# Middle tiles of a hybrid decoder layer in another order: one state unit per stage, pooled chunks ahead of outputs, half-width values, two-part rotations

## The diff under test

**Order on TensorE and VectorE.** State unit 0 runs whole while TensorE makes the pool chunks, which move ahead of the outputs; unit 1 is spread over the output stage, unit 2 stands in the gate stage. y_out of unit 0 goes to pS instead of pX. Window sums 0 and 1 stand in the gate stage, window sum 2 and its gate behind the next tile's front stage. The first two x transposes of the next tile stand ahead of the last gate chunk, and the next tile's x loads ahead of the stores on SyncE. GLU has two banks (pX and pB) and temporaries for two units.

**Memory.** A new batch's transposes, keys and values stand among the gate chunks of the tile before.

**Half-width values.** The values are stored 64 wide; eight matmuls of 64 output partitions (four with the values, four with ones) go to the two partition halves, so that the denominators lie as the values do: den_inverse is one Ln and one Exp, att_scale one operation.

**Two-part rotations.** The cosine and sine tables lie in one tile; rotate_in has two double-width and two single operations (six before), rotate_out two double-width ones and four others (eight before).

**Engines.** pool_gate and att_gate move from GpSimd to VectorE. The rstd of an output row is Ln and Exp on ScalarE; that of x is one power on GpSimd (epsilon enters as a 1025th element of the squared row). GpSimd keeps these powers, ssm_gate, the halo moves and the residual DMAs.

**Last tile.** Its first two output rows run in two parts among the GLUs, in four banks; x is loaded once more into the place of w_in after the last gate, and VectorE adds it (last_add) instead of the accumulating DMA.

The diff, cut to what sets the order and the costs:

```diff
                 e.wait_ge(pvmm.sem, pvmm.at(n, u))
                 if u > 0:
-                    e.wait_ge(ya.sem, ya.at(n, u - 1, 1))
-                e.activation(out=ld.v(np_=64), in_=pX.v([[1, 512]], p0=64, np_=64), func=AF.Ln).then_inc(den.sem, 1)
-                e.activation(out=ld.v(p0=64, np_=64), in_=pX.v([[1, 512]], off=512, np_=64),
-                             func=AF.Ln).then_inc(den.sem, 1)
-                e.wait_ge(den.sem, den.at(n, u, 1))
+                    e.wait_ge(ya.sem, ya.at(n, u - 1))
+                else:
+                    e.wait_ge(fr_sq.sem, fr_sq.at("x", n, 7))
+                e.activation(out=ld.v(), in_=pX.v([[1, 512]], off=512), func=AF.Ln).then_inc(den.sem, 1)
+                e.wait_ge(den.sem, den.at(n, u, 0))
                 e.activation(out=ld.v(), in_=ld.v(), func=AF.Exp, scale=-1.0).then_inc(den.sem, 1)
...
+            def out_rstd(n, j):
+                o = 4 * (j % 2)
+                e.wait_ge(o_sq.sem, o_sq.at(n, j))
+                e.activation(out=st_out.v([[1, 1]], off=o + 1), in_=st_out.v([[1, 1]], off=o), func=AF.Ln,
+                             scale=1.0 / D, bias=small.v([[1, 1]], off=22)).then_inc(o_ln.sem, 1)
+                e.wait_ge(o_ln.sem, o_ln.at(n, j))
+                e.activation(out=st_out.v([[1, 1]], off=o + 2), in_=st_out.v([[1, 1]], off=o + 1), func=AF.Exp,
+                             scale=-0.5).then_inc(o_r.sem, 1)
...
+            def rotate_in(n, c, part):
+                g2 = [[516, 2], [129, 4], [1, 128]]
+                xx = pX.v([[512, 2], [128, 4], [1, 128]])
+                a, b = TT.v([[129, 4], [1, 128]], off=1), TT.v([[129, 4], [1, 128]], off=517)
+                if part == 0:
+                    e.wait_ge(xmm.sem, xmm.at(n, c))
+                    if c > 0:
+                        e.wait_ge(rout.sem, rout.at(n, c - 1, 5))
+                    cs = csT.v([[1548, 2], [129, 4], [1, 128]], off=516 * c + 1)
+                    e.tensor_tensor(out=TT.v(g2, off=1), in0=xx, in1=cs, op=ALU.mult).then_inc(rin.sem, 1)
+                    e.wait_ge(rin.sem, rin.at(n, c, 0))
+                    e.tensor_tensor(out=GR.v([[129, 4], [1, 128]], off=1), in0=a, in1=b,
+                                    op=ALU.add).then_inc(rin.sem, 1)
+                    sc = csT.v([[-1548, 2], [129, 4], [1, 128]], off=1548 + 516 * c + 1)
+                    e.wait_ge(rin.sem, rin.at(n, c, 1))
+                    e.tensor_tensor(out=TT.v(g2, off=1), in0=xx, in1=sc, op=ALU.mult).then_inc(rin.sem, 1)
+                else:
+                    e.wait_ge(rin.sem, rin.at(n, c, 2))
+                    e.tensor_tensor(out=b, in0=b, in1=a, op=ALU.subtract).then_inc(rin.sem, 1)
...
+            def last_add(j):
+                k = (8 * N - 8 + j) % 3
+                e.wait_ge(x_last[j].sem, 16)
+                e.wait_ge(o_n.sem, o_n.at(N - 1, j))
+                e.tensor_tensor(out=on[k].v(), in0=on[k].v(), in1=xl.v([[1, 1024]], off=1024 * j),
+                                op=ALU.add).then_inc(o_x.sem, 1)
...
-                    out_row(n - 1, j)
                     residual(n - 1, j)
-                att_gate(n, 0)
-                pool_gate(n, 0)
-                att_gate(n, 1)
-                pool_gate(n, 1)
                 if n + 1 < N:
                     ahead(n)
...
-                for hh in range(2):
-                    for mc in range(2):
-                        ins = e.matmul(pX.v([[1, 512]], off=512 * hh),
-                                       lhsT=Vv.v([[1, 128]], off=((2 * a + hh) * 2 + mc) * 128),
-                                       rhs=PT.v([[1, 512]], off=(mc * 2 + hh) * 512), start=mc == 0, stop=mc == 1)
...
+                for mc in range(2):
+                    for part in range(2):
+                        for hh in range(2):
+                            w = ones.v() if part else Vv.v([[1, 64]], off=mc * 256 + a * 128 + 64 * hh)
+                            ins = e.matmul(pX.v([[1, 512]], off=512 * part, p0=64 * hh, np_=64), lhsT=w,
+                                           rhs=PT.v([[1, 512]], off=(mc * 2 + hh) * 512), start=mc == 0,
+                                           stop=mc == 1)
...
+            def gate_phase(n):
+                new = n + 1 < N and tiles[n + 1][1] == 0
+                y_out(n, 0)
+                gate_chunk(n, 0)
+                y_out(n, 1)
+                gate_chunk(n, 1)
+                y_transpose(n, 0)
+                y_transpose(n, 1)
+                state_in(n, 2)
+                gate_chunk(n, 2)
+                if new:
+                    memory_transposes(tiles[n + 1][0])
+                gate_chunk(n, 3)
+                if new:
+                    memory_kv(tiles[n + 1][0])
+                gate_chunk(n, 4)
+                y_out(n, 2)
+                gate_chunk(n, 5)
+                y_transpose(n, 2)
+                gate_chunk(n, 6)
+                if n + 1 < N:
+                    transposes(("x", n + 1, 0))
+                    transposes(("x", n + 1, 1))
+                gate_chunk(n, 7)
...
                 state_in(n, 0)
+                for k in range(3):
+                    pool_chunk(n, k, 0)
+                    pool_chunk(n, k, 1)
                 if n == 1:
                     e.wait_ge(wo_ld.sem, wo_ld.at(7))
                     e.wait_ge(wo_scaled.sem, wo_scaled.at(2))
                 for u in U:
                     out_half(n - 1, 2 * u, 0)
-                    if u == 2:
-                        state_in(n, 1)
                     scores(n, u, 0)
                     out_half(n - 1, 2 * u, 1)
+                    if u == 1:
+                        state_in(n, 1)
                     scores(n, u, 1)
                     out_half(n - 1, 2 * u + 1, 0)
+                    out_half(n - 1, 2 * u + 1, 1)
                     values(n, u)
-                    out_half(n - 1, 2 * u + 1, 1)
...
+            glu(N - 1, 0)
+            glu(N - 1, 1)
+            early, late_ = (0, 1, 2, 6, 7), (3, 4, 5)
+            out_half(N - 1, 0, 0, early)
+            out_half(N - 1, 0, 1, early)
+            glu(N - 1, 2)
+            out_half(N - 1, 1, 0, early)
+            out_half(N - 1, 1, 1, early)
```

744 lines of the change are left out of this document (358 added, 386 removed).

## The computation

```python
h = rmsnorm(x, g_pre)
proj = h @ w_in                                   # 1024 -> 2048
val, gate = proj[..., :1024], proj[..., 1024:]
y_pool = pool_mixer(val[..., :384])               # causal means over 2, 4, 8, 16 tokens, minus identity
y_ssm = s5_mixer(val[..., 384:768])               # complex diagonal state space, gelu, GLU
y_att = memory_attention(val[..., 768:], mem)     # 4 heads of 64 into 256 memory tokens of the batch
y = concat([y_pool, y_ssm, y_att]) * silu(gate)
x = x + rmsnorm(y @ w_out, g_post)
```

## The kernel as it stood

| | |
|---|---|
| time, median of 3 runs | 1266.43 us (1265.23 to 1266.84) |
| profiled execution, span of the slowest core | 1261.0 us |
| spans of the eight cores | 1256.9 to 1261.0 us |
| TensorE, VectorE, ScalarE, GpSimd busy | 1001.9, 791.4, 634.2, 409.2 us |
| tile 2: front, query, output, pool and gate stage | 25.5, 8.9, 48.0, 51.5 us |
| from the last gate chunk to the end | 74.6 us |

### Its profile

The page is one execution under the profiler, slowest core; times in us unless marked ns, Lnnn a source line. Parts: engine busy times, 40 slices in busy tenths (PEclk is TensorE's granted clock), DMA queues, the critical chain, the costliest instruction groups (busy, mean ns, idle before and its releaser), DMA issues.

```text
span 1261.0 us, 18387 instructions; the slowest of 8 cores (1256.9 to 1261.0 us)
## 1 busy us (share of the span) xinstructions
PE 1001.9 (79%) x6056; PEld 499.3 (40%) x6056; DVE 791.4 (63%) x995; ACT 634.2 (50%) x850; POOL 409.2 (32%) x535
## 2 busy tenths in 40 slices
PE   2366859797989879878889788987898889979772
PEld 2344414443454334533454244433453344424331
DVE  4566539656855678467954786467855596477521
ACT  4433368564365545555565536553655437543421
POOL 3730104413252216322542226221632235221331
PEclk9568779898999999999999999998999899998997
DMA  7452500226330570147031642066123722162037
GB/s 216 145 134 68 86 0 1 84 51 161 107 101 18 136 182 30 56 90 192 37 117 27 158 135 81 4 153 165 34 85 79 164 76 84 37 162 70 0 81 187
DMA packets 34909, 119.52 MB, mean 95 GB/s; under 512 B 4160, under 2 KB 5888, under 8 KB 34816
## 3 DMA queue, kind: packets, MB, share of 16 engines
q0 software_dynamic: 11952, 37.30, 17.9%
q1 hardware_dynamic: 20560, 72.65, 16.7%
q10 hardware_dynamic: 2304, 8.39, 2.2%
HBM read 88.50 MB, written 33.55 MB: 97 GB/s over the span
## 4 chain that ended last, share of the span: by engine, by line
PE 36%; DVE 30%; issue 14%; ACT 9%; POOL 6%; DMA 4%; DVEq 1%; SPq 0%; POOLq 0%; ACTq 0%
PE ps_all L1269 13%; DVE late L762 5%; PE ps_all L1263 5%; PE ps_all L1438 4%; PE ps_all L1248 4%; DVE late L761 4%; DVE SA L795 3%; DVE yaT L784 3%; DVE late L795 3%; DVE late L764 2%; DVE late L774 2%; POOL late L1096 2%; PE ps_all L1237 2%; PE ps_all L1392 1%; ACT hb L427 1%
## 5 line engine op out<-in xcount | busy, mean ns | idle before, releaser
L1269 PE MATMUL ps_all<-hT,wi 128*128 128x512 bf16 x1664 | 389.9, 392 | 1.7 <-ACT wi L359 1.6
L1438 PE MATMUL ps_all<-late,Gt 128*128 128x512 bf16 x1024 | 247.2, 389 | 22.4 <-DVE late L774 18.9
L1269 PEld LDWEIGHTS ps_all<-hT,wi 128*128 128x128 bf16 x1664 | 162.7, 101 | 199.3 <-issue 27.8
L1438 PEld LDWEIGHTS ps_all<-late,Gt 128*128 128x128 bf16 x1024 | 95.8, 99 | 151.5 <-issue 52.1
L774 DVE SCALAR_TENSOR_TENSOR late<-ps_all,st_out,gpost 128x1024 f32<-128x1024 f32 x64 | 82.1, 1283 | 115.1 <-POOL st_out L1061 101.0
L691 DVE TENSOR_SCALAR hb<-xn,st_in 128x1024 bf16<-128x1024 f32 x72 | 75.0, 1041 | 83.5 <-POOL st_in L1046 71.8
L1067 POOL DMA_DIRECT2D late<-x x64 | 57.1, 893 | 171.1 <-DVE late L774 161.6
L1079 POOL TENSOR_TENSOR Gt<-yaT,PT 128x1024 bf16<-128x1024 bf16 x16 | 40.2, 2512 | 212.7 <-ACT PT L466 212.7
L1248 PE MATMUL ps_all<-wi,hT 128*128 128x384 bf16 x512 | 96.3, 334 | 11.6 <-ACT hT L378 7.4
L795 DVE TENSOR_TENSOR_SCAN SA<-Up 96x1040 f32<-96x1040 bf16 (+1 forms) x32 | 76.4, 2388 | 35.7 <-ACT Up L455 35.2
L409 ACT ACTIVATE PT<-ps_all 128x1024 bf16<-128x1024 f32 x64 | 65.3, 1020 | 60.9 <-PE ps_all L1375 60.8
(11 more groups left out here) (133 smaller groups left out, 1570.2 us busy)
## 6 DMA issues: line engine op xcount, KB each, us to landing
xn<-x SPq DMA_DIRECT2D x64, 512.0 KB, 4.2
late<-x POOLq DMA_DIRECT2D x64, 512.0 KB, 5.8
out<-late SPq DMA_DIRECT2D x64, 512.0 KB, 3.1
...
```

What stands on the lines that cost most here:

```text
L1269: ins = e.matmul(bank.v([[1, 512]], off=512 * h), lhsT=wi.v([[1, 128]], off=dc * 2048 + col), rhs=hT.v([[1, 512]], off=dc * 1024 + 512 * h ...
L1438: ins = e.matmul(bank.v([[1, 512]], off=512 * h), lhsT=Gt.v([[1, 128]], off=c * 1024 + j * 128), rhs=wo.v([[1, 512]], off=c * 1024 + 512 * ...
```

## A guess before measuring

The prediction took TensorE's work plus VectorE's chain at a few places as the bound. Tiles -134, memory -4.5, head -9, tail -27 sum to -175: span 1261.0 to 1086, plus 5.4 carried gives 1091 us, range 1055 to 1140.

## Measured

The edit saved 13.5% of the run time.

| | before | after |
|---|---|---|
| time, median | 1266.43 us (1265.23 to 1266.84) | 1094.74 us (1092.65 to 1098.25) |
| ratio to before | | 0.8652 (0.8634 to 0.8670) |
| span of the slowest core in the profile | 1261.0 us | 1091.1 us |

A forecast was written before the change was run, and what follows sets the result against it.

The forecast's parts named there:

- The bound: Whole kernel: time is TensorE's work plus VectorE's chain at a few places; waits of 3.6 and 3.3 us shown.
- Front stage: Start of each tile: second GLU bank and earlier transposes remove 2.7 us of waiting, giving 22.0 us.
- Output stage: Output rows of each tile: 35.9 us of TensorE work plus 1.6 for late items, 37.5 instead of 48.0 us.
- rival (c): Value groups: half-width matmuls don't run in pairs, 0.86 us more per group, +24 us, 1115; chance 0.05.
- rstd on ScalarE: Output rows: Ln and Exp on 128x1 cost 0.4 to 1.3 us a row, 0.6 taken; ScalarE's work fits.
- Gate stage: End of each tile: third y_out waits 1.3 us for unit 2; 35.4 us instead of 41.1 without pool chunks.
- Rival (a): Output stage: three row buffers' turn stretches to 15.5 us through x loads, stage 42.6, +5.1 a tile, 1127; chance 0.13.
- Rival (b): Gate stage: slower VectorE gates and double-width operations delay unit 2 by about 5 us a tile, 1126; chance 0.10.
- Memory, mis-sized: Three tiles preceding new batches: memory work among gate chunks falls from 8.5 to 7.0 us each, -4.5 us in all.
- Head: Before tile 1: 7.1 us idle goes and about 2 more by fewer Ln, -9 us; tile 1 starts near 218.
- Tail: After the last gate chunk: 47.3 us instead of 74.6, -27, with 4.5 for pool_gate(2) including two GLUs.
- Rival (d): TensorE clock: denser work is granted a lower clock; below 0.80 the gain is eaten, at 0.75 1330 us; chance 0.03.

The follow-up runs named there:

- first run: Changed kernel with VectorE's scans and rotate_out of state unit 0 behind the first out_norm again, as before the change: 1143 us, ratio 0.8957.

## Review

### Why the prediction came out as it did, step by step

- **The bound.** That TensorE waits for VectorE's chain and not for its own work holds: one undone order on VectorE put 7 us back into every output stage (first run), and its wait is that of the earlier trace rows. The prediction priced a wait at its length. The runs show a second part: behind the waits of 5.4, 3.9 and 2.3 us above the granted clock fell towards the lower of its two levels (1.2 of 2.4 GHz) for some microseconds. So taking a wait away can give back more than its length.
- **Front stage:** 21.3 instead of 22.0, and the second bank is worth 2.2 of it (23.5 without).
- **Output stage:** 37.5 forecast, 36.9 measured; the price of the halves was right, and of the 1.6 allowed for waits 1.0 was used, by the score group's wait on its first Exp (0.8) and the value groups below.
- **Half-width values:** pairs run side by side; rival (c) is out. The 0.12 us more a group are 0.5 us a tile, 3 us in all, so the term "no change" was a little too small. By the Trainium skill (TensorEngine Tiling (Array Packing), Restrictions) column tiling switches fast weight load off. The prediction's estimate from that, 0.8 us a tile, is near in size, but the starts of the pairs put most of the 0.12 behind the last pair and not at each load. The cause was not tested. What the layout saves on ScalarE and VectorE (10 us) outweighs it.
- **rstd on ScalarE:** 0.49 a row against 0.6 assumed.
- **Gate stage, the step that failed:** "last scaling done at 3.2" counted Ln, Exp and scaling but not the out_norm ahead of them in VectorE's queue, which waits for a store. It was 6.4. TensorE reaches the second y_out at 4.6, so it waited there, and each later step of the chain came some 3 us late: rotate_out ended at 25.8 instead of 22.8. The third y_out then waited 2.2 instead of 1.3, and behind that wait the granted clock was 0.69 in mean from 446 to 450 us. The stage was 38.3 on the mean of tiles 2, 4 and 6 instead of 35.4. With a fourth buffer it is 35.4.
- **Rival (a)** was half true. The buffers' turn did reach 13 to 16 us (norms 4 and 7 of tile 2 share a buffer and start 16.0 apart), but not by x loads: in the output stage only residual and store transfers were under way. Nor did it stretch the output stage to the 42.6 us of the price: the first three rows find empty buffers, TensorE does not feel the waits of 1.1 to 1.8 us of rows 3, 5 and 6, and only the last norm's 4.1 reaches it, in the gate stage, at 3 us instead of 5. GpSimd's DMA issues came 0.5 us behind their norms, beside VectorE's operations; the hold-up that the Trainium skill (SBUF — State Buffer, "SBUF: two separate sides") describes does not show in them.
- **Rival (b):** out. Gates cost 1.21 (attention) and 2.0 (pool) on VectorE, against 1.28 taken; double-width rotation operations 1.22. The pool gates are over the 1.5 that was named as a sign of (b), but the first of them starts at 444.80, behind rotate_out, and so cannot delay the third y_out.
- **Memory, mis-sized:** 8.5 to 7.0 forecast; the tiles that make it have gate stages 4.2 us longer than the others, and moving it back costs 6 us a tile. In tile 1 of the changed kernel its matmuls (4.6) and its own waits (1.5 and 1.0) do make 7.1 us. The forecast left out that they cover the wait for unit 2 and keep the clock up; with four buffers, where that wait is only 1.4, the difference is 5.4.
- **Head:** 221.0 instead of 218.4; over the eight cores it is 213.1 to 222.2, so the miss lies within their spread, and its cause was not looked for. **Tail:** 49.6 instead of 47.3, as the wait for pool_gate(2) is 4.3 beside two GLUs of 2.9, not with them in 4.5 (pool gates are 2.0, not 1.3).
- **Rival (d):** from tile 1 on the granted clock of the changed kernel's profiled core was 1.00 in the four dense stages, and it fell only where waits remain. The low clock that the rival feared did occur elsewhere: 0.81 on two cores in the run with the gates on GpSimd, through a tile in which TensorE was busy nearly all the time. What set it there was not tested.

The total came within 4 us partly since misses cancel: gate stages +2.9 in tiles 2, 4 and 6, tail +2.3 and head +2.6 against front and output stages, -1.3 in each of seven tiles; where memory is made, the gate stage's miss and memory's (-2.8) cancel in the same tile. The span missed by 5.1 us (1086 forecast, 1091.1). The time came nearer by luck: the median is 3.6 us above the profiled span, where 5.4 were carried over.
